# One pass over the first condition columns, the modulation on two engines, and one walk for the rank product and the first query block

## The chip, the cores and the metric

The kernel runs on one core of a Trainium2 chip. The core has five engines that follow their own instruction streams: TensorE (PE, matrix products), VectorE (DVE), ScalarE (ACT), GpSimd (POOL) and SyncE (SP, which here only issues loads). They wait for each other through semaphores. The metric is the device time in microseconds (us) of one execution; lower is better.

## The reference

One layer of a streaming encoder is computed for 256 prompt rows and 64 sample rows (320 in all), 1024 features wide, in float32. What matters here is its beginning:

```
mod = silu(c) @ w_cond + b_cond                  # (1024) @ (1024, 6144), one c per group
shift_m, scale_m, gate_m, shift_f, scale_f, gate_f = split(mod, 6)
h    = layer_norm(x) * (1 + scale_m) + shift_m
proj = h @ w_in                                  # (320, 1024) @ (1024, 8208)
qa, ka, va, ga, lra, qb, kb, vb, gate_a, gate_b = split(proj)
```

After it come a gated linear attention on qa, ka, va with a low-rank gate from lra (16 columns), a stick-breaking attention on qb, kb, vb, their merge and output product, and a mixture of 32 experts with three 2 MB weight matrices each. Eight outputs are returned.

## The kernel before

Features lie on the 128 partitions in eight pieces, k = 0 to 7, and the 320 rows along the free dimension. Every projection of `h` is made in float32r as three products per k: `h_hi` with `w_hi`, `h_lo1` with `w_hi`, `h_hi` with `w_lo`, where hi is a value rounded to float32r and lo the remainder. A block is 128 output columns: 8 k times 3 products, 24 matmuls of 320 columns each. The weights come in 2 MB chunks of 512 columns (four blocks). `projection_groups` (L65) writes the order down: `GROUPS` lists what PE makes, `DENSE` lists the chunks, each with its place in the SBUF (a slot of `ring`). Chunks of `w_in` alternate between slots 0 and 1; the first half of va has a place of its own, `extra` (EXTRA_SLOT). SP issues the loads in the order of `turn` (L445) and waits at each until the chunk that held the place before has been consumed.

For a block, ACT rounds the raw weights (`high`, L819, into `w_hi`), POOL makes the remainder in place (`rest`, L605), PE multiplies (`feat`, L1166), and ACT copies the result out of the PSUM (`take`, L741) and then rounds the block three further on. So ACT waits in `high` when a chunk has not landed, and whatever ACT has to do next waits with it.

The start: SP loads four chunks of 512 columns of `w_cond` (shift and scale of the first modulation) into slots 0, 1, 2 and `cond_slot`, each with all 1024 contraction rows, in pieces of 2 KB. PE turns `c` and the biases, then for each chunk makes its 32 small products (`cond_rows`, L1100: M = 32, N = 128, four column groups of the array), ACT copies the row block to `crow`, PE turns it (`cond_turn`, L1112), ACT copies the columns to `mod`. Between the first and the second chunk PE also turns the normalised rows (L1138 to L1147), and DVE copies these to `htmp`. Ahead of the third and the fourth chunk PE makes 6 and 10 filler products (L1104). DVE adds the biases in two steps (L1698): after chunks 0 and 2 for k = 0 to 3, after 1 and 3 for k = 4 to 7. In each step DVE modulates the even k (L1711), rounds them (L1714) and makes their remainder (L1716), ACT modulates the odd k (`modulate`, L801) and rounds them, and POOL makes their remainder (L620 to L623). PE then makes the rank product of lra (L1177, 16 output columns) k by k as these come, with a filler behind each k, and after it the blocks qa, ka, va, qb, kb, vb. Between the qb and kb blocks stand the products of the eight decay levels (`level`, L1203), for which ACT and DVE prepare the factors.

## Time and profile before

| | us |
|---|---|
| median of 3 runs (1010.43 to 1012.62) | 1011.91 |
| the profiled execution, its own time | 1012.01 |
| its span, first to last instruction | 1010.3 |
| PE busy | 918.7 (91%) |
| DVE busy | 412.4 (41%) |
| ACT busy | 275.5 (27%) |
| POOL busy | 307.6 (30%) |

The profile shows one execution. Busy time is the time in which an engine had an instruction under way; matmuls overlap, so a busy PE is not PE at its peak. In a row of the timeline the bracket names the time for which the engine had been idle before, and what ended it. Float32 matmuls appear as two records each. In the chain of waits each piece begins where the one before released it, so its pieces add up to the span.

### The profile page before, as it was taken

The page shows a single profiled execution, that of the slowest core. Times are in us where ns is not written, and L with a number is a line of the kernel's source. Part 1 is how long each engine was busy: PE and PEld are TensorE (multiplying, and loading weights), DVE is VectorE, ACT ScalarE, POOL GpSimd, SP SyncE. Part 2 cuts the span into 40 slices and gives each one's busy share as a digit, 9 for nine tenths or more (in the row PEclk, how much of TensorE's full clock was granted, in tenths as well). Part 3 has the DMA queues.
Part 4 walks back from the last instruction along what each step waited for, and adds up shares of the span by engine and source line. Part 5 has one row for each costly group of instructions (what it writes and reads, how often), then busy time and mean ns, then how long its engine had stood idle before and what let it go on. Part 6 is the DMA issues. An engine that isn't in the chain of part 4 may idle for free.

```text
span 1010.3 us, 14598 instructions
## 1 busy us (share of the span) xinstructions
PE 918.7 (91%) x5865; PEld 615.4 (61%) x5877; DVE 412.4 (41%) x890; ACT 275.5 (27%) x458; POOL 307.6 (30%) x257
## 2 busy tenths in 40 slices
PE   1899999999999999999999999999998989888895
PEld 1689999986998988998644334344343333333331
DVE  2401165516553236668954233233332232322327
ACT  1455353451766577442320000000000000000110
POOL 7465465450433344660101111111111111111204
PEclk9999999999999999999998999999999999999998
DMA  9962437539568673397598999999999999999992
GB/s 324 328 135 84 76 92 137 102 98 258 150 213 223 157 260 126 97 361 279 216 406 332 428 423 424 426 426 425 426 425 426 424 427 425 427 426 424 424 352 94
DMA packets 61549, 295.67 MB, mean 293 GB/s; under 512 B 7577, under 2 KB 9249, under 8 KB 48634
## 3 DMA queue, kind: packets, MB, share of 16 engines
q1 hardware_dynamic: 50568, 277.41, 74.4%
q10 hardware_dynamic: 4914, 9.28, 2.6%
q0 software_dynamic: 6016, 8.26, 2.4%
q8 instruction: 37, 0.61, 0.2%
q14 instruction: 14, 0.11, 0.0%
HBM read 291.55 MB, written 14.70 MB: 303 GB/s over the span
## 4 chain that ended last, share of the span: by engine, by line
PE 55%; DMA 30%; DVE 8%; ACT 3%; issue 2%; POOL 1%; SPq 0%; DVEq 0%; ACTq 0%
DMA ring<-in_w_exp_up 19%; PE bank L1528 15%; DMA ring<-in_w_in 7%; PE bank L1551 7%; PE bank L1159 6%; PE bank L1161 6%; PE bank L1160 6%; PE bank L1108 2%; DMA ring<-in_w_cond 2%; DMA cond_slot<-in_w_cond 2%; PE bank L1518 1%; DMA ring<-in_w_branch_a 1%; PE bank L1540 1%; DVE hf L2097 1%; ACT hf L1018 1%
## 5 line engine op out<-in xcount | busy, mean ns | idle before, releaser
L612 POOL TENSOR_TENSOR w_lo<-ring,w_hi 128x1024 fp32r<-128x1024 f32 x76 | 187.7, 2482 | 190.2 <-ACT w_hi L829 190.1
L1528 PE MATMUL bank<-ring,hf 128*64 128x512 f32 x992 | 220.6, 597 | 17.1 <-DMA ring<-in_w_exp_up 17.0
L1159 PE MATMUL bank<-h_hi,w_hi 128*128 128x320 f32 x576 | 182.6, 317 | 4.0 <-ACT vb L770 2.0
L1161 PE MATMUL bank<-h_hi,w_lo 128*128 128x320 f32 x576 | 178.0, 309 | 0.0
L1528 PEld LDWEIGHTS bank<-ring,hf 128*64 128x64 f32 x992 | 76.0, 138 | 158.7 <-issue 146.8
L1018 ACT ACTIVATE hf<-bank 64x512 f32<-64x512 f32 x31 | 18.2, 588 | 429.7 <-PE bank L1528 429.7
L1551 PE MATMUL bank<-ring,he 128*64 128x512 f32 x512 | 130.3, 655 | 0.7 <-DVE he L2101 0.5
L1160 PE MATMUL bank<-h_lo,w_hi 128*128 128x320 f32 x384 | 118.6, 309 | 0.0
L1159 PEld LDWEIGHTS bank<-h_hi,w_hi 128*128 128x128 f32 x576 | 108.2, 188 | 10.0 <-issue 3.7
L1161 PEld LDWEIGHTS bank<-h_hi,w_lo 128*128 128x128 f32 x576 | 108.1, 188 | 0.0
L657 POOL DMA_INDIRECT xrow<-expert_inputs,sidx x31 | 31.8, 1024 | 240.3 <-DVE sidx L2067 233.7
L2097 DVE TENSOR_TENSOR hf<-hf,bank 64x512 f32<-64x512 f32 x31 | 21.4, 690 | 200.9 <-ACT hf L1018 200.9
L829 ACT ACTIVATE w_hi<-ring 128x1024 fp32r<-128x1024 f32 x76 | 79.8, 1052 | 43.5 <-DMA ring<-in_w_in 33.3
L1551 PEld LDWEIGHTS bank<-ring,he 128*64 128x64 f32 x512 | 38.7, 150 | 69.7 <-issue 66.6
L666 POOL DMA_INDIRECT expert_rows<-ystage,sidx x30 | 30.4, 1014 | 146.4 <-DVE ystage L2082 146.4
L1160 PEld LDWEIGHTS bank<-h_lo,w_hi 128*128 128x128 f32 x384 | 72.2, 188 | 0.0
L1160 PE MATMUL bank<-oa_hi,w_hi 128*128 128x320 f32 x192 | 59.3, 309 | 0.0
L2082 DVE SCALAR_TENSOR_TENSOR ystage<-bank,share,hf 128x512 f32<-128x512 f32 x32 | 24.0, 751 | 85.9 <-issue 52.7
L1487 PEld LDWEIGHTS bank<-vcol,onehot 128*128 128x128 f32 (+1 forms) x192 | 26.7, 192 | 26.0 <-issue 23.5
L1540 PE MATMUL bank<-ident,hf 64*128 64x64 f32 x124 | 20.7, 287 | 19.1 <-DVE hf L2097 19.1
L1160 PEld LDWEIGHTS bank<-oa_hi,w_hi 128*128 128x128 f32 x192 | 36.1, 188 | 0.0
L1839 DVE SCALAR_TENSOR_TENSOR sp<-bank,ab 128x512 f32<-128x512 f32 x16 | 11.0, 688 | 52.6 <-ACT ab L910 52.6
(413 smaller groups left out, 1276.5 us busy)
## 6 DMA issues: line engine op xcount, KB each, us to landing
ring<-in_w_exp_down SPq DMA_DIRECT2D x32, 2048.0 KB, 30.1
ring<-in_w_exp_gate SPq DMA_DIRECT2D x31, 2048.0 KB, 28.3
ring<-in_w_exp_up SPq DMA_DIRECT2D x31, 2048.0 KB, 32.6
ring<-in_w_in SPq DMA_DIRECT2D x15, 2048.0 KB, 13.9
cond_slot<-in_w_cond SPq DMA_DIRECT2D x9, 2048.0 KB, 8.1
ring<-in_w_cond SPq DMA_DIRECT2D x3, 2048.0 KB, 20.4
ring<-in_w_branch_b SPq DMA_DIRECT2D x2, 2048.0 KB, 10.8
ring<-in_w_branch_a SPq DMA_DIRECT2D x2, 2048.0 KB, 10.4
```

Of the source, the lines that this page charges most:

```text
L612: pool.tensor_tensor(w_lo_of[slot][:, :, c], raw[:, :, c], w_hi[:, :, c].bitcast(F32), ALU.subtract)\
L657: pool.indirect_dma_start(out=xrow[b][:, :], out_offset=None, in_=hbuf[:, :], in_offset=bass.IndirectOffsetOnAxis(ap=sidx[r][:, 1:2], axis=0),
L666: pool.indirect_dma_start(out=ybuf[:, :], out_offset=bass.IndirectOffsetOnAxis(ap=sidx[r][:, 0:1], axis=0), in_=ystage[b][:, :], in_offset ...
L829: X.activation(w_hi[:, :, c], raw[:, :, c], ACT.Copy).then_inc(S["hi_ready"], 1)
L1018: X.activation(gs[SLOTS:P, :], bank[1][0:SLOTS, :], ACT.Silu).then_inc(S["gs_ready"], 1)
L1159: mm(b, hi[:, k, c], x_hi[:, k, :], start=(k == 0), stop=False)
L1160: mm(b, hi[:, k, c], x_lo[:, k, :], start=False, stop=False)
L1161: last = mm(b, lo[:, k, c], x_hi[:, k, :], start=False, stop=(k == KT - 1))
L1528: last = mm(bank[1][64 * q:64 * q + 64, :], xg[:, k % 4, k // 4, :], ring[s + q][:, k * FF:k * FF + FF], start=(k == 0), stop=(k == KT - 1 ...
L1540: last = nc.tensor.transpose(bank[6][:, f * SLOTS:(f + 1) * SLOTS], quarters[:, f, :], ident[0:SLOTS, 0:SLOTS])
L1551: last = mm(bank[3][64 * c:64 * c + 64, :], he[:, f, :], ring[s + 2][:, f * D + c * CB:f * D + c * CB + CB], start=(f == 0), stop=(f == FT ...
L2097: V.tensor_tensor(gs[0:SLOTS, :], gs[SLOTS:P, :], bank[1][SLOTS:P, :], ALU.mult).then_inc(S["hrow_ready"], 1)
```

## The change

The first four condition chunks become five loads by contraction rows (`FIRST_CONDS`): k = 0 and 1, 2 and 3, 4 and 5, then 6 and 7 alone, each row piece with all 2048 columns (8 KB in one piece), into slots 0, 1, 2, `cond_slot` and 6. SP waits for nothing before them, nor before the load of qa, which now goes to `extra`. PE multiplies each as it lands (`first_cond`), 512 columns wide, all into one bank; ACT copies the whole row block once, PE turns it in four pieces, ACT copies all columns at once, and DVE adds all biases in one step. The +1 of the scale goes on the biases beforehand. PE waits for POOL's last constants already before the third load and puts 7 and 2 fillers between the last three.

The modulation is divided by `ACT_K` and `DVE_MADE`: ACT modulates and rounds k = 1 and 3, then rounds the first weight block, then k = 4, 6, 7. DVE does k = 0, 2, 5, all eight remainders, and the weight remainders of the first two blocks. POOL starts its weight remainders with the third block. PE makes the rank product of k = 0 to 3, then the first query block of k = 0 to 3, then both for each of k = 4 to 7, in two banks.

Places: qa and the second half of va share `extra`; the first half of va and the second half of qb have slot 0; ka and the first half of qb slot 1; from kb on they alternate as before. POOL's clearing of the end of `kb`, which lies over `extra`, moves from behind va's fourth block to behind its eighth.

```diff
--- before.py
+++ after.py
@@ -56,7 +56,10 @@
 ROW_BANKS = (7, 2, 6)
-COND_ORDER = (0, 2, 1, 3)
+FIRST_CONDS = ((0, (0, 1)), (1, (2, 3)), (2, (4, 5)), (COND_SLOT, (6,)), (6, (7,)))
+ACT_K = (1, 3, 4, 6, 7)
+DVE_MADE = (("hi", 0), ("lo", 0), ("lo", 1), ("hi", 2), ("lo", 2), ("lo", 3), ("w_lo", 0), ("lo", 4), ("hi", 5), ("lo", 5),
+            ("lo", 6), ("lo", 7), ("w_lo", 1))
@@ -70,7 +73,7 @@
         if slot is None:
-            slot = sum(c[2] < DENSE_RING for c in chunks) % DENSE_RING
+            slot = (sum(c[2] < DENSE_RING for c in chunks) + 1) % DENSE_RING
         chunks.append((matrix, col, slot))
@@ -87,16 +90,17 @@
         if i % 4 == 0:
-            chunk(matrix, first + i * P, EXTRA_SLOT if (name, i) == ("va", 0) else None)
+            chunk(matrix, first + i * P, EXTRA_SLOT if (name, i) in (("qa", 0), ("va", 4)) else None)
             weight[0] = len(chunks) - 1
...
-    for n, c in enumerate(COND_ORDER):
-        cond(c, n)
-        turned()
+    for slot, ks in FIRST_CONDS:
+        chunk("first_cond", ks, slot)
+    groups.append(("cr", 0, "act", len(chunks) - 1))
+    groups.append(("ct", 0, "act", None))
     groups.append(("lra", 0, "act", None))
@@ -236,6 +240,7 @@
         ck = wgt
+        first_crow = wgt[0]
         ke = pd[0]
@@ -375,6 +380,8 @@
+            if i < len(FIRST_CONDS):
+                return S["proj_ready"], 1
             return S["proj_ready"], max(n for n, g in enumerate(GROUPS) if g[3] == i) + 1
@@ -434,8 +441,8 @@
                 before = [n for n in range(i) if DENSE[n][2] == DENSE[i][2]]
-                if DENSE[i][2] == EXTRA_SLOT:
-                    return freed(i - 1)
+                if i <= len(FIRST_CONDS):
+                    return 0
                 if DENSE[i][2] in OUT_SLOTS:
@@ -444,10 +451,15 @@
-                return freed(i) - (1.5 if DENSE[i][0] == "cond" and DENSE[i][2] == COND_SLOT else 0)
+                return freed(i) - (1.5 if DENSE[i][0] == "cond" else 0)
...
                 name, c0, slot = DENSE[i]
+                if name == "first_cond":
+                    dst = (cond_slot if slot == COND_SLOT else ring[slot])[:, 0:len(c0) * 4 * CB].rearrange("p (k n) -> p k n", n=4 * CB)
+                    src = a["w_cond"][0].rearrange("(k p) n -> p k n", p=P)[:, c0[0]:c0[-1] + 1, 0:4 * CB]
+                    sp.dma_start(dst, src).then_inc(arrived(i)[0], 16)
+                    continue
                 before = [n for n in range(i) if DENSE[n][2] == slot]
@@ -613,17 +625,13 @@
-            rests = [0]
+            rests = [2]
             pool.wait_ge(S["lra_hi"], 1)
...
                 .then_inc(S["lra_lo"], 1)
-            for k in range(1, KT, 2):
-                pool.wait_ge(S["h_act"], k // 2 + 1)
-                pool.tensor_tensor(h_lo1[:, k, :], htmp[k], h_hi[:, k, :].bitcast(F32), ALU.subtract)\
-                    .then_inc(S["h_pool"], 1)
             second = PROJECTIONS.index(group_index("qb", 0))
-            rest(second)
-            pool.wait_ge(S["proj_ready"], group_index("va", 3) + 1)
+            rest(second + 3)
+            pool.wait_ge(S["proj_ready"], group_index("va", 7) + 1)
             pool.memset(kb[:, :, T:T + 64], 0.0)
@@ -744,7 +752,12 @@
                 act.wait_ge(S["proj_ready"], n + 1)
-                if name == "cr":
+                if (name, i) == ("cr", 0):
+                    ins = X.activation(first_crow[:, :], src[:, :], ACT.Copy)
+                elif (name, i) == ("ct", 0):
+                    ins = X.activation(mod[:, 0:2 * KT, :].rearrange("p (m j) g -> p m j g", j=4),
+                                       src[:, :].rearrange("p (j m c) -> p m j c", j=4, m=4)[:, :, :, 0:2], ACT.Copy)
+                elif name == "cr":
                     ins = X.activation(crow[:, :], src[:, 0:P], ACT.Copy)
@@ -789,14 +802,10 @@
-            def take_cond(order):
-                for c in order:
-                    take("cr", c)
-                    take("ct", c)
-
-            take_cond(COND_ORDER[0:2])
             act.wait_ge(S["lra_in"], 48)
             X.activation(w_lra_hi[:, :, :], w_lra[:, :, :], ACT.Copy).then_inc(S["lra_hi"], 1)
+            take("cr", 0)
+            take("ct", 0)
@@ -810,10 +819,6 @@
             modulate(3)
-            take_cond(COND_ORDER[2:4])
-            act.wait_ge(S["mod_ready"], 2)
-            modulate(5)
-            modulate(7)
             act.dma_start(s0[:, :, :], a["state_gla"][0, 0].rearrange("h k v -> k h v")).then_inc(S["misc_in"], 16)
@@ -828,7 +833,10 @@
-            for n in range(3):
+            high(0)
+            for k in ACT_K[2:]:
+                modulate(k)
+            for n in range(1, 3):
                 high(n)
@@ -1097,11 +1105,9 @@
-            def cond_rows(idle=0):
+            def cond_rows():
                 b = free_bank()
-                for _ in range(idle):
-                    mm(b[:, 0:P], ident[:, :], ident[:, :], start=True, stop=True)
                 w = chunk()
@@ -1131,9 +1137,20 @@
+            def first_cond(i):
+
+                slot, ks = FIRST_CONDS[i]
+                pe.wait_ge(*arrived(i))
+                w = (cond_slot if slot == COND_SLOT else ring[slot])[:, 0:len(ks) * 4 * CB].rearrange("p (k n) -> p k n", n=4 * CB)
+                for r, k in enumerate(ks):
+                    for m in range(4):
+                        last = mm(bank[0][32 * m:32 * m + 32, :], silu_c[:, k, :], w[:, r, m * CB:m * CB + CB], start=(k == 0),
+                                  stop=(k == KT - 1), skip_group_check=True)
+                return last
+
             pe.wait_ge(S["silu_ready"], 1)
-            cond_rows()
-            cond_turn()
+            first_cond(0)
+            first_cond(1)
             pe.wait_ge(S["xn_ready"], 3)
@@ -1145,38 +1162,68 @@
             last.then_inc(S["xn_t"], 1)
-            for idle in (0, 6, 10):
-                cond_rows(idle)
-                cond_turn()
-
-            def three(b, c, hi, lo, x_hi, x_lo, first=False, ready=None):
+            pe.wait_ge(S["const_ready"], 2)
+            for i, idle in ((2, 7), (3, 2), (4, 0)):
+                last = first_cond(i)
+                idle_products(bank[2], idle)
+            close(last)
+            pe.wait_ge(S["taken_act"], 1)
+            b = free_bank()
+            for j in range(4):
+                last = nc.tensor.transpose(b[:, j * P:j * P + P], first_crow[:, j * P:j * P + P], ident[:, :])
+            close(last)
+
+            def three(b, c, hi, lo, x_hi, x_lo, ready=None):
                 for k in range(KT):
-                    if first:
-                        pe.wait_ge(S["h_pool" if k % 2 else "h_dve"], k // 2 + 1)
                     if ready:
...
                     last = mm(b, lo[:, k, c], x_hi[:, k, :], start=False, stop=(k == KT - 1))
-                    if first and k:
-                        idle_products(bank[6], 1)
                 return last
...
                 b = free_bank()
-                pe.wait_ge(S["lo_ready"], n + 1)
+                pe.wait_ge(*((S["h_dve"], DVE_MADE.index(("w_lo", n)) + 1) if n < 2 else (S["lo_ready"], n - 1)))
                 close(three(b[:, 0:T], slice((n % 4) * P, (n % 4 + 1) * P), w_hi, w_lo_of[DENSE[GROUPS[g[0]][3]][2]], x_hi, x_lo,
...
             pe.wait_ge(S["const_ready"], 2)
-            b = free_bank()
-            close(three(b[0:RANK, 0:T], slice(0, RANK), w_lra_hi, w_lra_lo, h_hi, h_lo1, first=True))
-            idle_products(bank[6], 3)
-            for i in range(4):
+            lra_bank, qa_bank = bank[g[0] % PROJ_BANKS], bank[(g[0] + 1) % PROJ_BANKS]
+            idle_products(lra_bank, 5)
+
+            def parts(b, hi, lo, k):
+
+                mm(b, hi, h_hi[:, k, :], start=(k == 0), stop=False)
+                mm(b, hi, h_lo1[:, k, :], start=False, stop=False)
+                return mm(b, lo, h_hi[:, k, :], start=False, stop=(k == KT - 1))
+
+            def rank_rows(k):
+
+                pe.wait_ge(S["h_dve"], DVE_MADE.index(("lo", k)) + 1)
+                return parts(lra_bank[0:RANK, 0:T], w_lra_hi[:, k, :], w_lra_lo[:, k, :], k)
+
+            def first_query(k):
+
+                return parts(qa_bank[:, 0:T], w_hi[:, k, 0:P], w_lo_of[EXTRA_SLOT][:, k, 0:P], k)
+
+            for k in range(4):
+                rank_rows(k)
+                idle_products(bank[6], 1)
+            pe.wait_ge(S["h_dve"], DVE_MADE.index(("w_lo", 0)) + 1)
+            for k in range(4):
+                first_query(k)
+            for k in range(4, KT):
+                last = rank_rows(k)
+                if k == KT - 1:
+                    close(last)
+                last = first_query(k)
+            close(last)
+            for i in range(1, 4):
                 feat(h_hi, h_lo1)
@@ -1367,7 +1414,7 @@
-                pe.wait_ge(S["mod_ready"], 3)
+                pe.wait_ge(S["mod_ready"], 2)
                 pe.wait_ge(S["kb_tok"], 6)
@@ -1671,6 +1718,8 @@
             ch.add(V.tensor_copy(cols[:, :], bank[7][:, 0:72]))
+            ch.done()
+            ch.add(V.tensor_scalar(cols[:, 24:32], cols[:, 24:32], 1.0, None, ALU.add))
             reciprocal(1, 0, 3)
@@ -1695,26 +1744,27 @@
-            for j in range(2):
-                dve.wait_ge(S["taken_act"], taken_count(group_index("ct", 2 + j), "act"))
-                ch.done()
-                for first in (4 * j, KT + 4 * j):
-                    ch.add(V.tensor_tensor(mod[:, first:first + 4, :], mod[:, first:first + 4, :],
-                                           cols[:, 16 + first:20 + first].unsqueeze(2).to_broadcast([P, 4, 2]), ALU.add))
-                ch.done()
-                first = KT + 4 * j
-                V.tensor_scalar(mod[:, first:first + 4, :], mod[:, first:first + 4, :], 1.0, None, ALU.add)\
-                    .then_inc(S["mod_ready"], 1)
-                dve.wait_ge(S["mod_ready"], j + 1)
-                for k in (4 * j, 4 * j + 2):
+            dve.wait_ge(S["taken_act"], taken_count(group_index("ct", 0), "act"))
+            ch.done()
+            V.tensor_tensor(mod[:, 0:2 * KT, :], mod[:, 0:2 * KT, :],
+                            cols[:, 16:16 + 2 * KT].unsqueeze(2).to_broadcast([P, 2 * KT, 2]), ALU.add).then_inc(S["mod_ready"], 1)
+            dve.wait_ge(S["mod_ready"], 1)
+            raw = ring[EXTRA_SLOT][:, :].rearrange("p (k n) -> p k n", k=KT)
+            for n, (part, k) in enumerate(DVE_MADE):
+                if part == "hi":
                     for g_, c in ((0, slice(0, SEQ)), (1, slice(SEQ, T))):
...
                     ch.done()
-                    ch.add(V.tensor_copy(h_hi[:, k, :], htmp[k]))
-                    ch.done()
-                    V.tensor_tensor(h_lo1[:, k, :], htmp[k], h_hi[:, k, :].bitcast(F32), ALU.subtract)\
-                        .then_inc(S["h_dve"], 1)
+                    last = V.tensor_copy(h_hi[:, k, :], htmp[k])
+                elif part == "lo":
+                    dve.wait_ge(*((S["h_act"], ACT_K.index(k) + 1) if k in ACT_K else (S["h_dve"], n)))
+                    last = V.tensor_tensor(h_lo1[:, k, :], htmp[k], h_hi[:, k, :].bitcast(F32), ALU.subtract)
+                else:
+                    c = slice(k * P, k * P + P)
+                    dve.wait_ge(S["hi_ready"], k + 1)
+                    last = V.tensor_tensor(w_lo_of[EXTRA_SLOT][:, :, c], raw[:, :, c], w_hi[:, :, c].bitcast(F32), ALU.subtract)
+                last.then_inc(S["h_dve"], 1)
...
                 n = TR[t]
```

## Rows read from the trace of the kernel before

**Rows 1.** The page's chain that ended last, by engine.
```profile
PE 55%; DMA 30%; DVE 8%; ACT 3%; issue 2%; POOL 1%; SPq 0%; DVEq 0%; ACTq 0%
```

**Rows 2.** Loads view: packets and rate, 600:900, then 20:35.
```profile
DMA packets 11876, 127.69 MB, mean 426 GB/s; under 512 B 3385, under 2 KB 3385, under 8 KB 4305
...
DMA packets 2867, 5.80 MB, mean 387 GB/s; under 512 B 42, under 2 KB 42, under 8 KB 2866
```

**Rows 3.** Chain of waits, 0:62: start us, us, what.
```profile
25.12 2.23 PE bank L1141 x16
...
34.98 2.23 PE bank L1104 x20
```

**Rows 4.** Timeline, 39:62: start us, us, instruction, idle before.
```profile
44.80 0.32 PE L1159 MATMUL bank<-h_hi,w_lra_hi 128*16 128x320 f32 x1 [0.97 <-DVE h_lo L1716]
...
45.92 1.04 PE L1098 MATMUL bank<-mask_sb,ident_b 128*128 128x512 bf16 x4
...
50.93 0.38 ACT L755 ACTIVATE qa<-bank 128x256 f32<-128x256 f32 x1 [4.36 <-PE bank L1161]
```

**Rows 5.** Timeline of ACT and PE, 126:177.
```profile
129.36 1.06 ACT L829 ACTIVATE w_hi<-ring 128x1024 fp32r<-128x1024 f32 x1 [6.59 <-DMA ring<-in_w_in]
...
133.02 0.39 PE L1159 MATMUL bank<-h_hi,w_hi 128*128 128x320 f32 x1 [1.46 <-POOL w_lo L612]
...
175.35 1.91 PE L1219 MATMUL bank<-pd 128*128 128x128 f32 x15 [1.50 <-DVE acc L1770]
```

**Rows 6.** Chain of waits, 62:260.
```profile
114.21 15.13 DMA ring<-in_w_in
```

**Rows 7.** Timeline of SP's issues, 11:30.
```profile
11.32 5.32 SPq L466 DMA_DIRECT2D ring<-in_w_cond  x1
...
24.31 0.37 SPq L466 DMA_DIRECT2D ring<-in_w_in  x1
...
29.94 0.37 SPq L466 DMA_DIRECT2D ring<-in_w_in  x1
```

**Rows 8.** Loads view of these issues: size, us to landing.
```profile
ring<-in_w_cond SPq DMA_DIRECT2D x1, 2048.0 KB, 20.4
...
ring<-in_w_in SPq DMA_DIRECT2D x1, 2048.0 KB, 12.8
...
ring<-in_w_in SPq DMA_DIRECT2D x1, 2048.0 KB, 16.2
```

**Rows 9.** Timeline of PE, 20:30.
```profile
20.62 3.64 PE L1108 MATMUL bank<-ring,silu_c 128*32 128x128 f32 x64 [12.24 <-DMA ring<-in_w_cond]
...
27.92 1.95 PE L1108 MATMUL bank<-ring,silu_c 128*32 128x128 f32 x64
```

**Rows 10.** Timeline of POOL, its last constant.
```profile
24.83 0.18 POOL L601 CAST q_iota<-bt 32x1 f32<-32x1 int32 x1
```

**Rows 11.** Groups by shape: busy us, mean ns, idle before.
```profile
L612 POOL TENSOR_TENSOR w_lo<-ring,w_hi 128x1024 fp32r<-128x1024 f32 x6 | 14.5, 2435 | 3.0 <-ACT w_hi L829 2.9
...
L829 ACT ACTIVATE w_hi<-ring 128x1024 fp32r<-128x1024 f32 x7 | 7.2, 1055 | 0.0
...
L842 ACT ACTIVATE la<-bank 128x512 f32<-128x512 f32 x2 | 1.2, 599 | 0.0
...
L1895 DVE TENSOR_TENSOR out_lo<-ring,w_lo 128x1024 fp32r<-128x1024 f32 x4 | 4.8, 1216 | 0.0
```

**Rows 12.** Timeline of DVE and ACT, 31:36.
```profile
31.61 0.64 DVE L1711 TENSOR_SCALAR pd<-pd,mod 128x256 f32<-128x256 f32 x2
31.68 0.93 ACT L804 ACTIVATE pd<-pd,mod 128x256 f32<-128x256 f32 x2 [0.67 <-DVE mod L1706]
...
32.65 0.49 DVE L1716 TENSOR_TENSOR h_lo<-pd,h_hi 128x320 fp32r<-128x320 f32 x1
33.02 0.92 ACT L804 ACTIVATE pd<-pd,mod 128x256 f32<-128x256 f32 x2
...
34.63 1.09 DVE L1716 TENSOR_TENSOR h_lo<-pd,h_hi 128x320 fp32r<-128x320 f32 x1
```

## The prediction

> **What bounds the kernel now.** I read the page first: TensorE (PE) is busy 91% of a span of 1010.3 us (the small table), and the chain that ended last is 55% PE and 30% DMA [rows 1]. The DMA share belongs mostly to the expert stage, which streams at 426 GB/s, against 387 GB/s for the first pieces [rows 2]; the change does not touch it. Then I read the chain of the first 62 us, where the change acts. It runs through the first condition load, four rounds of condition products with their turns and fillers [rows 3], the modulation, and the split of the first weights on POOL. From 47.1 us on PE has work without a break: the first query product (24 products in float32r, 0.147 us apart: 3.53) ends near 50.9, when ACT takes it [rows 4]. Third, I read where PE stops later: 1.46 us before the second half of the qb weights and 1.50 us before a level product [rows 5]; the former because its load, issued at 114.21, takes 15.1 us [rows 6]. The profiled execution took 1012.01 us, 1.7 us more than its span and 0.1 us above the median of 1011.91; I predict against 1012.01.
>
> So the price of the change is how much earlier the first query product ends, plus what becomes of the stops behind it. Everything in between follows PE: each later weight load waits for products, and so does SP's first expert load (L472).
>
> **First condition columns.** Removed: three of four rounds of row copy, turn and column copy, the 6 and 10 filler products (2.23 us of the chain for the 10, [rows 3]), and the split of the modulation in two steps. The bytes stay: 8.39 MB. Before, the last of these loads, issued at 11.32 [rows 7], lands 20.4 us later [rows 8], at 31.7. They now come in 8 KB pieces instead of 2 KB ones. No row shows 8 KB pieces of this matrix. Bounds: 387 GB/s, where the landing stays at 31.7, and the 426 of the expert slices [rows 2], where 21.7 us of streaming become 19.7 and it lands at 29.7. I take 418, nearer to the long pieces: 30.1. Two contraction rows then land about every 5.0 us: 15.1, 20.1, 25.1, then one row each at 27.6 and 30.1.
>
> The Trainium skill, "DMA: Bandwidth & Descriptors", section "Where 436 GB/s comes from", says that for HBM to SBUF the HBM side binds at about 358 GB/s. By that these bytes would take 23.4 us, the landing would be at 33.4 and the total 3 us above mine; the rows above already show 387 and 426, so the measurement decides and I give it no chance.
>
> The products keep their columns: 16,384 columns in all, in 512-wide pieces instead of 128-wide ones. One old group (a quarter of them) took 1.95 us, or 3.64 us right after the long wait [rows 9]; a contraction row is half such a group, so 0.97 us, at worst 1.82. The new wait for POOL's constants ends at 25.0 [rows 10]; behind it stand the third to fifth load's products, none of which can start before 25.1 anyhow. So: third load 25.15 to 27.1, seven fillers of about 0.2 us each (four take 1.04 us with their tail, [rows 4]) to 28.6, sixth row to 29.6, two fillers to 30.0, last row 30.25 to C = 31.2 (32.8 if the load lands at 31.7).
>
> After C: ACT copies a 128x512 row block, 0.60 us by L842 [rows 11]; four turns on PE, 0.6 (sixteen took 2.23, [rows 3]); the column copy and one DVE add (the scale's +1 has moved to idle time), about 0.2 each; five hand-overs of 0.02 to 0.05. That is 1.8 us, so the modulation values are ready at M = 33.0; the old first modulation starts at 31.6 [rows 12], but only with half of them.
>
> **Two engines modulate, one walk.** ACT needs 1.34 us for one k (31.68 to 33.02), DVE 1.04 for a modulated k (31.61 to 32.65) and 0.45 to 0.49 for a remainder when POOL is quiet; while POOL made one of its own, the same DVE step took 1.09 [rows 12]. POOL now does none of these until its first weight split, so I use the quiet figures. ACT: two k by M + 2.9, then the first weight block, 1.06 [rows 11], by M + 3.95. Its load queues straight behind the condition loads; before, it landed 5.4 us after them (24.31 + 12.8 = 37.1, [rows 7, 8]); now 35.5, before ACT asks at 35.9. DVE: two modulated k and four remainders, 3.9, then the weight remainder, 1.22 on DVE by L1895 instead of 2.44 on POOL [rows 11], by M + 5.2. PE has by then done four of the rank products. Left are twelve sets of three products, 0.147 us apart (four rank, eight query), 5.3 us, with the last modulated k (ACT: M + 7.9, remainder M + 8.4) in time. First query product ends at M + 10.6 = 43.6. Against 50.9: 7.3 us.
>
> Next in line, the second query block needs DVE's second remainder (ACT's block at M + 9.0, DVE done at M + 10.2) and the third POOL's (M + 10.0 + 2.4 = M + 12.4, needed at M + 14.1). Both are just in time; a miss on the first costs what it is late.
>
> **The moved loads.** The ka and va loads on SP now wait for C instead of 24.3 and 29.9, but they stand behind the qa load, which streams until about 33.6, so the engines do not run dry. ka landed 9.0 us after qa (29.94 + 16.2 = 46.1, [rows 7, 8]); now about 44.6, plus 1.4 because ACT's state load (0.52 MB) comes 7 us sooner, 46.0. ACT asks for it near 47.7 and PE could not use it before 54.2, so nothing. ACT issues the state load between two of its steps, as before. POOL's clearing of kb moves from behind va's fourth block to behind its eighth, where POOL waits for ACT's next block anyway; without that cover it would delay one split that PE needs some microseconds later, so nothing.
>
> **The extra place used twice.** qa and the second half of va share it; the second half of qb then goes into the slot of va's first half and waits for its fourth product instead of the eighth. It is issued some 15 us earlier, and lands before anyone asks. ACT asked for it at 122.8 (129.36 - 6.59) and PE at 131.6 (133.02 - 1.46) [rows 5]; with the weights there, ACT's 1.06 and POOL's 2.44 [rows 11] are done by 126.4, so the 1.46 us go and nothing takes their place. The order of the two ring slots from qb on is as before, so the 1.50 us stop at the level product and its like stay.
>
> **Sum.** 7.3 + 1.46 = 8.75; 1012.01 - 8.75 = 1003.3 us. Own range 1002.6 (landing 29.7, hand-overs shorter) to 1006.
>
> **Rivals.**
> Slow products (10%): PE is slow after long idling: the first group took 3.64 us instead of 1.95 [rows 9], and the turns right behind it are 139 ns apart (16 in 2.23) where fillers of the same width are 111 apart (20 in 2.23, [rows 3]). Together that was 1.69 + 0.45 = 2.1 us. In the new order PE waits in several short stops between C and M + 5.2. If it entered the walk as slow as that, it would lose the same again: 1005.4. Against it: a stop of 0.97 us in the old walk left the product behind it at 0.32 us [rows 4], and there are fillers; the page's granted clock is 1.00, the 2.4 GHz level, in all these stretches, so durations must tell. The Trainium skill, "TensorE: Matmul & The Clock Gate", Part 1, says that the throttled state is the default, that activity lifts it, and that the moment shifts from run to run; the slow first group agrees.
>
> A new stop for the old (6%): qb's stop goes but DVE's second remainder, the level chain or ACT takes it back: 1004.8.
>
> Gain absorbed (6%): the expert stage is paced by loads at 426 GB/s and ends when the bytes end; if its loads did not start earlier, nothing is seen, 1012. For it: DMA's 30% of the chain [rows 1]. Against: SP waits for PE's last branch product before the first of them.
>
> Slow rows (5%), the other side: equal 2 MB loads differ widely here; the qb one took 15.1 us alone [rows 6], about 140 GB/s, while the first query load followed its predecessor in 5.4. If eight-kilobyte pieces fell to that kind of rate, the walk would start later than before. At 387 the total is 1004.9; each us of later landing adds one; break-even is a landing at 38.8, or 290 GB/s. At 140 the 8.39 MB take 60 us instead of 21.7: 1043. Against: no w_cond load showed it.
>
> That the walk does not merge, because DVE's order holds PE up, would leave the old end minus the earlier M: included in the second rival.
>
> **Chances.** 70% forecast, 10, 6, 6 and 5% the rivals, the remaining 3% split. About 2 us (0.2%) is what a measurement can tell from no change. Faster: 70 + 10 + 6 + 2 = 88%; same 6%; slower 6%. The range goes down to 1001 (the own lower end without the 1.50 us level stop, should the earlier loads remove that too) and up to 1007.8 (1.6 us of later landing and the slow products together make 1007.0; the rest for a new stop).
>
> **What would show it.** Right: the last w_cond load lands near 30 and the copy of 128x512 starts near 31.2; the modulation starts near 33; ACT takes the first query block near 43.6; PE does not stop before qb's fifth block. The rest of the trace is the old one moved 8.75 us. Wrong: a landing after 32, PE stops inside the walk after the weight remainder, or a stretch between qb and the experts that is longer than before.

## The result, and the profile after

The changed kernel takes 1002.33 us (median of 4, 1001.33 to 1003.61) against 1011.17 for the kernel before beside it (median of 4, 1009.88 to 1012.62): 8.84 us less. The recorded ratio of the runs, which is not the quotient of these two medians (0.9913), is 0.9898, interval 0.9876 to 0.9919: 8.2 to 12.5 us less with its centre at 10.3. The forecast was 1003.3, by a sum of 8.75 us, with 1002.6 to 1006 as the range of the sum and 1001 to 1007.8 as the wider one; the measured median lies 0.3 us below the first and inside the second. The profiled execution took 1001.57 us, its span is 999.8, 10.5 less than before.

The page's chain by engine, which answers to [rows 1], has not changed its shape:

```profile
PE 55%; DMA 30%; DVE 8%; ACT 3%; issue 3%; SPq 0%; ACTq 0%; POOLq 0%
```

The loads of the first condition columns, by SP's timeline (start, length) for the last two issues:

```profile
4.07 0.47 SPq L461 DMA_DIRECT2D cond_slot<-in_w_cond  x1
4.59 0.99 SPq L461 DMA_DIRECT2D ring<-in_w_cond  x1
5.62 2.03 SPq L478 DMA_DIRECT2D extra<-in_w_in  x1
```

and by the loads view (size, us to landing) for the first, the last but one, the last and the qa load, with the rate from 10 to 28 us:

```profile
ring<-in_w_cond SPq DMA_DIRECT2D x1, 2048.0 KB, 12.5
...
cond_slot<-in_w_cond SPq DMA_DIRECT2D x1, 1024.0 KB, 23.7
...
ring<-in_w_cond SPq DMA_DIRECT2D x1, 1024.0 KB, 25.7
...
extra<-in_w_in SPq DMA_DIRECT2D x1, 2048.0 KB, 30.3
...
DMA packets 1425, 7.46 MB, mean 415 GB/s; under 512 B 428, under 2 KB 428, under 8 KB 546
```

The last row lands at 4.59 + 25.7 = 30.3 (forecast 30.1), qa at 35.9 (35.5). TensorE's timeline from 12 to 33 us shows the first three condition products waiting for their loads (bracket: idle before, and for what); the last two start right behind the fillers (L1106):

```profile
15.12 3.64 PE L1147 MATMUL bank<-ring,silu_c 128*32 128x512 f32 x16 [7.03 <-DMA ring<-in_w_cond]
20.25 1.92 PE L1147 MATMUL bank<-ring,silu_c 128*32 128x512 f32 x16 [1.49 <-DMA ring<-in_w_cond]
...
25.45 1.92 PE L1147 MATMUL bank<-ring,silu_c 128*32 128x512 f32 x16 [0.74 <-DMA ring<-in_w_cond]
27.53 1.46 PE L1106 MATMUL bank<-mask_sb,ident_b 128*128 128x512 bf16 x6 [0.16 <-issue]
28.92 1.06 PE L1147 MATMUL bank<-cond_slot,silu_c 128*32 128x512 f32 x8
29.92 0.60 PE L1106 MATMUL bank<-mask_sb,ident_b 128*128 128x512 bf16 x2
30.45 1.07 PE L1147 MATMUL bank<-ring,silu_c 128*32 128x512 f32 x8
```

Behind it, ACT and DVE in order of time: row copy, column copy, bias add, modulation, weight block, weight remainder, and the first query block:

```profile
31.59 0.60 ACT L756 ACTIVATE wgt<-bank 128x512 f32<-128x512 f32 x1 [8.06 <-PE bank L1147]
32.93 0.20 ACT L758 ACTIVATE mod<-bank 128x32 f32<-128x32 f32 x1 [0.74 <-PE bank L1173]
33.22 0.19 DVE L1749 TENSOR_TENSOR mod<-mod,cols 128x32 f32<-128x32 f32 x1 [7.02 <-issue]
33.51 0.93 ACT L813 ACTIVATE pd<-pd,mod 128x256 f32<-128x256 f32 x2 [0.38 <-DVE mod L1749]
...
36.25 1.06 ACT L834 ACTIVATE w_hi<-extra 128x1024 fp32r<-128x1024 f32 x1
37.34 1.22 DVE L1766 TENSOR_TENSOR w_lo<-extra,w_hi 128x1024 fp32r<-128x1024 f32 x1
...
44.75 0.36 ACT L768 ACTIVATE qa<-bank 128x256 f32<-128x256 f32 x1
```

So C = 31.5, M = 33.4. PE's last product of that block is under way from 43.85 to 44.16; ACT takes it a little late, at 44.75, because it takes the rank rows first. What PE still waits for from 34 to 260 us (in total, times, longest; the four largest) answers to [rows 4, 5]:

```profile
PE bank L1181 <- ACT vb L783: 1.9, 2, 1.6
PE bank L1201 <- DVE h_lo L1762: 1.5, 2, 1.0
PE bank L1305 <- DVE ckT L1850: 1.5, 1, 1.5
PE bank L1266 <- DVE acc L1820: 1.1, 1, 1.1
```

The qb stop on POOL (1.46) is not among them, and the level stop is 1.1 instead of 1.50. Read off the two traces, the kernel after is ahead by 6.73 us at qa's fourth block, 8.42 at qb's last block, 8.85 at kb's last, 8.83 at gtb's last block, and 10.5 at the end.

### The profile page after: what moved, and what is told of

It is laid out like the page before. It is cut to its first block, busy times and chain, and to the rows that moved or that the text cites. A ratio compares the mean times of both kernels' runs of the same rounds, so it can differ in the third digit from the quotient of the medians.

```text
span 999.8 us, 14160 instructions
## 1 busy us (share of the span) xinstructions
PE 914.5 (91%) x5649; PEld 605.8 (61%) x5661; DVE 414.0 (41%) x889; ACT 275.9 (28%) x455; POOL 297.9 (30%) x251
## 4 chain that ended last, share of the span: by engine, by line
PE 55%; DMA 30%; DVE 8%; ACT 3%; issue 3%; SPq 0%; ACTq 0%; POOLq 0%
DMA ring<-in_w_exp_up 19%; PE bank L1575 15%; PE bank L1181 7%; PE bank L1598 7%; PE bank L1183 6%; PE bank L1182 6%; DMA ring<-in_w_in 5%; DMA ring<-in_w_cond 2%; DMA expert_inputs<-hf 1%; DMA ring<-in_w_branch_a 1%; PE bank L1565 1%; DVE hf L2147 1%; PE bank L1587 1%; ACT hf L1026 1%; PE bank L1114 1%
## 5 line engine op out<-in xcount | busy, mean ns | idle before, releaser
L624 POOL TENSOR_TENSOR w_lo<-ring,w_hi 128x1024 fp32r<-128x1024 f32 x72 | 177.3, 2472 | 183.8 <-ACT w_hi L834 183.7
L1181 PE MATMUL bank<-h_hi,w_hi 128*128 128x320 f32 x568 | 179.9, 317 | 3.4 <-ACT vb L783 1.9
L1183 PE MATMUL bank<-h_hi,w_lo 128*128 128x320 f32 x568 | 175.5, 309 | 0.0
L1575 PEld LDWEIGHTS bank<-ring,hf 128*64 128x64 f32 x992 | 78.7, 138 | 155.4 <-issue 155.4
L1182 PE MATMUL bank<-h_lo,w_hi 128*128 128x320 f32 x376 | 116.1, 309 | 0.0
L834 ACT ACTIVATE w_hi<-ring 128x1024 fp32r<-128x1024 f32 x72 | 75.7, 1051 | 35.9 <-DMA ring<-in_w_in 27.2
```

The source lines that it names most:

```text
L624: pool.tensor_tensor(w_lo_of[slot][:, :, c], raw[:, :, c], w_hi[:, :, c].bitcast(F32), ALU.subtract)\
L834: X.activation(w_hi[:, :, c], raw[:, :, c], ACT.Copy).then_inc(S["hi_ready"], 1)
L1181: mm(b, hi[:, k, c], x_hi[:, k, :], start=(k == 0), stop=False)
L1182: mm(b, hi[:, k, c], x_lo[:, k, :], start=False, stop=False)
L1183: last = mm(b, lo[:, k, c], x_hi[:, k, :], start=False, stop=(k == KT - 1))
L1575: last = mm(bank[1][64 * q:64 * q + 64, :], xg[:, k % 4, k // 4, :], ring[s + q][:, k * FF:k * FF + FF], start=(k == 0), stop=(k == KT - 1 ...
```

## The experiments

Whole times scatter by several us, so the runs are told apart by points in their traces first. In the table, "mod" is where ACT's first modulation starts, "walk" the time from there to qa's fourth block, "qb" the time from qb's first block to its last, "gtb" the time of gtb's last block, "rest" from there to the end of the span. Ratios are against the kernel before, run beside them, with their intervals. Each trace is one execution.

| kernel | mod | walk | qb | gtb | rest | ratio |
|---|---|---|---|---|---|---|
| before | 31.68 | 29.81 | 33.02 | 386.73 | 623.6 | 1 |
| after | 33.51 | 21.25 | 31.32 | 377.90 | 621.9 | 0.9898 (0.9876 to 0.9919) |
| e0_after | 35.61 | 21.26 | 31.32 | 379.62 | 625.8 | 0.9907 (0.9872 to 0.9942) |
| e1_late_qb | 35.69 | 21.26 | 32.25 | 380.87 | 622.3 | 0.9917 (0.9887 to 0.9948) |
| e2_split_walk | 33.06 | 25.67 | 31.32 | 387.19 | 621.2 | 0.9909 (0.9878 to 0.9941) |
| e3_no_fillers | 32.63 | 22.42 | 31.31 | 376.98 | 622.8 | 0.9915 (0.9886 to 0.9944) |
| e4_places_only | 31.70 | 29.80 | 31.31 | 384.50 | 621.6 | 0.9993 (0.9969 to 1.0017) |
| e5_pool_splits | 34.21 | 22.46 | 31.32 | 379.63 | 621.4 | 0.9922 (0.9895 to 0.9948) |
| e6_short_pieces | 33.31 | 24.94 | 31.31 | 382.54 | 623.0 | 0.9940 (0.9919 to 0.9961) |
| e7_late_walk | 34.16 | 27.65 | 31.32 | 384.38 | 625.0 | 0.9970 (0.9951 to 0.9990) |
| e8_no_early_fillers | 33.31 | 21.26 | 31.32 | 377.59 | 621.4 | 0.9907 (0.9874 to 0.9940) |
| e9_four_late | 33.15 | 21.26 | 31.32 | 378.84 | 623.7 | 0.9906 (0.9873 to 0.9940) |
| e10_one_engine | 34.26 (DVE) | 26.91 | 31.32 | 388.13 | 626.0 | 0.9965 (0.9949 to 0.9982) |

**The changed kernel again (e0_after).** No edit.

> The changed kernel itself, in five rounds, so that the others of this chip can be set against it. My theory (the walk starts about 6.8 us sooner, the stop before qb's fifth block goes, both carried to the end): 8.5 to 9.5 us less than before, ratio about 0.991. The rival that the expert stage gives more on top (the profile of after ended 10.5 us sooner): 10 to 11 us, ratio 0.990 or less.

The gain is there again: 1003.22 us, median of 6 (the control in what follows). The trace shows what one profile of the changed kernel could not. Here the second condition group (k = 2, 3) was slow too, in TensorE's timeline:

```profile
20.42 3.64 PE L1147 MATMUL bank<-ring,silu_c 128*32 128x512 f32 x16 [2.29 <-DMA ring<-in_w_cond]
...
31.02 1.06 PE L1147 MATMUL bank<-cond_slot,silu_c 128*32 128x512 f32 x8
```

With the turns, the third group and seven fillers queued behind it, the sixth row's product starts 2.1 us later than in the profile after (28.92), and so does the modulation, though the last load landed only 0.2 us later. Why the group is slow in some executions is taken up under the rivals. The walk then takes the same 21.26 us.

**The qb load held back (e1_late_qb).** One part undone: SP waits for va's last block before it loads qb's second half.

```diff
                 if before:
                     sp.wait_ge(*consumed(before[-1]))
+                if (name, c0) == ("in", 3088 + CB):
+                    sp.wait_ge(S["proj_ready"], group_index("va", 7) + 1)
```

> Changed kernel, but the load of the second half of qb waits for va's eighth product again. My theory: PE stops before qb's fifth block again for about 1.5 us and loses about 1.7 us with the restart; gain over before falls from about 8.8 to about 7 us; everything up to va's last block stays 6.7 us ahead of before. Rival (the stop was hidden, the next late thing took its place): no change against the changed kernel within 0.5 us.

The stop is back at its place, but shorter, because this load took 14.3 us where that of before took 15.1 [rows 6]. PE's timeline and ACT's waits from 112 to 150 us:

```profile
127.73 0.39 PE L1183 MATMUL bank<-h_hi,w_hi 128*128 128x320 f32 x1 [0.70 <-POOL w_lo L626]
```

```profile
ACT w_hi L836 <- DMA ring<-in_w_in: 5.8, 1, 5.8
```

The eight qb blocks take 0.93 us more than in the changed kernel, 0.23 more than the bracket says. Before it was 33.02 - 31.32 = 1.70 for a bracket of 1.46, 0.24 more. A stop of PE costs about a quarter of a us beside its bracket in both; matmuls overlap (0.31 us each, 0.147 apart), and the first after a stop has none to lie under. The rival (no change within 0.5 us) falls. The trace is 4.5 us ahead of before at qa's fourth block, not 6.7, because the second condition group was slow here too.

**The walk split (e2_split_walk).** One part undone: all eight k of the rank product, then all eight of the first query block.

```diff
-            for k in range(4):
-                rank_rows(k)
-                idle_products(bank[6], 1)
...
+            for k in range(KT):
+                last = rank_rows(k)
+                idle_products(bank[6], 1 if k < KT - 1 else 0)
+            close(last)
+            pe.wait_ge(S["h_dve"], DVE_MADE.index(("w_lo", 0)) + 1)
+            for k in range(KT):
+                last = first_query(k)
```

> Changed kernel, but the whole rank product ahead of the first query product. My theory: the rank product ends with the last remainder, near M + 8.9, then 24 products of 0.147 us, so the first query block ends near M + 12.4 instead of M + 10.6: 1.8 us later, and the total with it. Rival (the walk is held by ACT and DVE anyway, merging gives nothing): within 0.5 us of the changed kernel.

4.4 us later, not 1.8. In the split walk PE waits for the remainders behind the weight one (39.66 and 41.09), and after that for a few us its products take 0.47 us instead of 0.31. In the timeline of PE, then in the windows view (after each window: its length, PE, PEld, DVE, ACT, POOL busy, the granted clock, DMA share, GB/s):

```profile
39.66 0.32 PE L1201 MATMUL bank<-h_hi,w_lra_hi 128*16 128x320 f32 x1 [1.63 <-DVE h_lo L1758]
...
41.09 0.32 PE L1201 MATMUL bank<-h_hi,w_lra_hi 128*16 128x320 f32 x1 [0.59 <-DVE h_lo L1758]
...
42.30 0.47 PE L1202 MATMUL bank<-h_lo,w_lra_hi 128*16 128x320 f32 x1
```

```profile
42.00:44.00 2.00, 2.00 (x8) 0.93 (x7) 1.48 (x2) 1.62 (x2) 0.30 (x1) 0.50 1.02 108
44.00:46.00 2.00, 2.00 (x13) 2.00 (x12) 0.00 (x0) 0.43 (x1) 2.00 (x1) 0.78 0.95 216
```

The granted clock is 0.50 there, the 1.2 GHz level. So in this execution the merged walk is worth the stops and also the clock that they cost. For the other five executions that is not shown: the median is 0.9 us over that of the changed kernel, and the two intervals are too wide to tell 4.4 us from none. (A further 5.8 us by vb's last block in this profile lies at vb's loads, with 4.7 us of PE waits there against 1.9; it is not in the median, 1004.09, and is not put down to the edit. It is the longest of the six executions, 1010.15.)

**No fillers (e3_no_fillers).** All 18 fillers of the start removed: 7, 2, 5 and 4 single ones.

```diff
-            for i, idle in ((2, 7), (3, 2), (4, 0)):
+            for i, idle in ((2, 0), (3, 0), (4, 0)):
...
-            idle_products(lra_bank, 5)
...
-                idle_products(bank[6], 1)
```

> Changed kernel without its 18 filler products ahead of and in the walk. My theory: the last condition row still waits for its load, so C moves by at most 0.1 us; with PE at full speed no change, within 0.4 us. Rival (slow products): without fillers PE enters the walk slow, its products stand about 0.29 us apart instead of 0.147 for some of it, and the total is 1 to 3 us later.

The fillers cost and give. The modulation starts 0.9 us sooner than in the profile after, although the second group was slow (3.64). And the walk takes 1.17 us longer; its windows:

```profile
34.00:36.00 2.00, 1.76 (x6) 0.71 (x6) 1.93 (x7) 1.97 (x5) 0.00 (x0) 0.50 1.03 224
36.00:38.00 2.00, 1.92 (x8) 0.96 (x8) 1.86 (x4) 1.97 (x5) 0.00 (x0) 0.50 1.03 165
38.00:40.00 2.00, 2.00 (x8) 2.00 (x9) 1.93 (x6) 1.94 (x6) 0.00 (x0) 0.50 1.00 150
```

In the changed kernel the same windows show 1.00. What PE did before: here it had waited 2.22 us for the first `h_lo` with nothing in it, there five fillers lay in that gap. That it costs only 1.17 us, because PE waits for DVE in part of that stretch anyway, is argued and not tested. At qa's fourth block the two effects leave 0.3 us, and the totals (1004.60, the control 1003.22) can't tell them apart.

**The places alone (e4_places_only).** The kernel before with one part of the change. Not shown below: the first two condition chunks trade their slots 0 and 1, and the load for `extra` no longer has a turn of its own.

```diff
-            chunk(matrix, first + i * P, EXTRA_SLOT if (name, i) == ("va", 0) else None)
+            chunk(matrix, first + i * P, EXTRA_SLOT if (name, i) in (("qa", 0), ("va", 4)) else None)
...
-            slot = sum(c[2] < DENSE_RING for c in chunks) % DENSE_RING
+            slot = (sum(c[2] < DENSE_RING for c in chunks) + 1) % DENSE_RING
...
-            rest(second)
-            pool.wait_ge(S["proj_ready"], group_index("va", 3) + 1)
+            rest(second + 3)
+            pool.wait_ge(S["proj_ready"], group_index("va", 7) + 1)
```

> The kernel before with one part of the change alone: qa and the second half of va share the extra place, the second half of qb goes into the slot of va's first half; the first condition stage and the walk stay as they were. Theory (the parts add up, and this one is worth the qb stop with the refill of PE's pipe behind it): ACT takes the first query block at 50.9 as before, first to last qb block 31.3 us instead of 33.0, so 1.7 us less by qb's last block and 1.7 to 2.1 by kb's last, and about 1010.1 us against 1012.0. Rival 1 (the 1.7 us belongs to the faster start, which moved the loads): 33.0 us between the qb blocks as before, no gain. Rival 2 (the level product takes it back): 31.3 between the qb blocks, but the stop at the level product grows from 1.50 us and nothing is left at kb's last block.

Its trace is that of before to 0.02 us up to qb's first block (118.83 and 118.81), and then the qb blocks take 31.31. At kb's last block it is ahead by 1.70. PE's waits from 112 to 192 us, all of them:

```profile
PE bank L1217 <- DVE acc L1768: 1.5, 1, 1.5
PE bank L1127 <- ACT ab L763: 0.2, 1, 0.2
```

So the places give 1.70 us by themselves, and nothing takes their place; both rivals fall in the trace. The ratio (0.9993, to 0.9969 at its lower end) can't show 0.17%. The level stop stays at 1.5 here, so the 0.4 us by which it is shorter in the changed kernel come with the other parts.

**POOL splits (e5_pool_splits).** One part undone: the weight remainders of the first two blocks on POOL.

```diff
-DVE_MADE = (..., ("lo", 3), ("w_lo", 0), ("lo", 4), ..., ("lo", 7), ("w_lo", 1))
+DVE_MADE = (..., ("lo", 3), ("lo", 4), ..., ("lo", 7))
...
-            rests = [2]
+            rests = [0]
...
-            pe.wait_ge(S["h_dve"], DVE_MADE.index(("w_lo", 0)) + 1)
+            pe.wait_ge(S["lo_ready"], 1)
```

> The changed kernel with one part undone: POOL makes the weight remainders of the first two blocks too (as before), DVE does only modulation and the remainders of h. Theory (the first of these remainders is the last thing that the first query product waits for: 2.44 us on POOL in place of 1.22 on DVE): the first query product starts 1.2 us later after the modulation values are ready than in the changed kernel (5.2 us there, 6.4 here) and ACT takes the block 1.2 us later; 1003.5 against 1002.3. Rival 1 (DVE is slowed too while POOL makes its remainder, as rows of before showed, 1.09 for 0.49): 2.4 us later or more. Rival 2 (PE is the bound of the walk): the same as the changed kernel.

The walk is 1.21 us longer, as the first theory had it. PE's wait for POOL, and what stood beside it on POOL and DVE:

```profile
PE bank L1201 <- POOL w_lo L624: 1.3, 1, 1.3
```

```profile
38.08 2.36 POOL L624 TENSOR_TENSOR w_lo<-extra,w_hi 128x1024 fp32r<-128x1024 f32 x1 [12.54 <-ACT w_hi L834]
...
39.37 1.43 DVE L1762 TENSOR_TENSOR h_lo<-pd,h_hi 128x320 fp32r<-128x320 f32 x1 [1.36 <-ACT h_hi L816]
```

DVE's step was slowed too (1.43 for 0.49; it ends 0.36 after POOL), but PE was not waiting for it.

**Short pieces (e6_short_pieces).** The first three loads in 2 KB pieces, as six of 1 MB.

```diff
-                    sp.dma_start(dst, src).then_inc(arrived(i)[0], 16)
+                        for r in range(2):
+                            sp.dma_start(dst.rearrange("p (m k n) -> p m k n", k=2, n=CB)[:, :, r, :],
+                                         src[:, r, :].rearrange("p (m n) -> p m n", n=CB)).then_inc((S[f"short{i}"], arrived(i)[0])[r], 16)
```

> The changed kernel with its first three loads of w_cond (6 contraction rows of 8) in pieces of 2 KB, as before, instead of 8 KB; the last two keep 8 KB. Theory (the piece sets the rate, 387 GB/s before against 415 in the changed kernel): the third of these loads lands 1.1 us later than in the changed kernel (26.4 against 25.3), the last one 1.1 us later (31.4 against 30.3), the modulation starts up to 1.0 us later where the loads are what it waits for. Rival (the rate comes from another cause, the order of the loads or what else is under way): the landings stay within 0.3 us.

A miss in part. The piece does set the rate: in 40 slices from 10 to 28 us it is near 385 GB/s and goes over 400 where the 8 KB pieces follow:

```profile
GB/s 340 366 363 371 365 378 387 387 387 387 387 382 382 396 382 396 378 391 387 387 387 396 373 391 382 387 391 387 387 382 401 469 446 419 437 382 473 328 492 382
```

But the last row lands at 30.1, no later than in the changed kernel, and the modulation starts at 33.31. Only 4.2 MB behind the first of these loads are in short pieces (0.8 us at 385 instead of 415 GB/s), so I had the size wrong; and the first had landed by 14.3, 0.8 sooner than in the profile after, which hid the rest. That was luck: the ten traces with long pieces have 14.35 to 15.64 there. The cost came elsewhere: SP needs 10.61 us to issue the six, qa's load is issued at 17.10 instead of 5.62 and lands 2.3 us later, at 38.2 (that the one is the cause of the other is read from these rows, not tested). SP's issues, and ACT's wait:

```profile
2.50 10.61 SPq L465 DMA_DIRECT2D ring<-in_w_cond  x6
...
17.10 0.63 SPq L483 DMA_DIRECT2D extra<-in_w_in  x1
```

```profile
38.19 1.06 ACT L839 ACTIVATE w_hi<-extra 128x1024 fp32r<-128x1024 f32 x1 [2.12 <-DMA extra<-in_w_in]
```

PE then waits 2.3 us for the weight remainder, its granted clock goes to 0.51 and 0.64 from 42 to 46 us, and the walk is 3.7 us longer. The total is 1007.28.

**A late walk (e7_late_walk).** 45 instead of 5 fillers ahead of the walk: `idle_products(lra_bank, 45)`.

> The changed kernel with 45 instead of 5 filler products ahead of the walk: 40 more of 0.21 us, so the rank products start about 7.3 us later and then wait for nothing; the first query product ends about 6.2 us later (near 50.2). Theory (what the start gains or loses goes to the end one for one): all later blocks to branch b's last and the end are about 6.2 us later, 1008.5 against 1002.3 for the changed kernel. Rival (the middle or the expert stage absorbs a late start, paced by its loads): under 2 us at the end, under 1004.

The walk is 6.40 us longer and begins 0.65 later, so qa's fourth block is 7.05 behind the profile after; gtb's last block is 6.48 behind, and the median, 1010.01, is 6.8 over that of the control (by the ratios 6.4). All but 0.6 us of a late start is still there at gtb, the totals show no less, and the rival falls.

**No early fillers (e8_no_early_fillers), four late ones (e9_four_late).** The lists of fillers between the condition rows become (0, 0, 0) and (0, 4, 0) instead of (7, 2, 0); the 5 and 4 stay.

```diff
-            for i, idle in ((2, 7), (3, 2), (4, 0)):
+            for i, idle in ((2, 0), (3, 0), (4, 0)):
```

> The changed kernel without the 7 and the 2 filler products between the condition rows; the 5 and the 4 of the walk stay. Theory (the early fillers only stand in the way, above all where the second condition group takes 3.64 us; the late ones hold PE's clock): the last condition product ends when its load has come, the modulation starts near 32.6 whatever the second group took, the walk takes as long as in the changed kernel (21.25 us from the first modulation to the fourth query block) at a granted clock of 1.00, so 0.9 us sooner than the profile of the changed kernel and 3.0 sooner than its second profile; total 1001.4 to 1002.3. Rival (the early fillers hold the clock too): 22.4 us from the modulation to the fourth query block, with a stretch at 0.50, and no gain over the changed kernel.

> As the one without early fillers, but with four filler products (0.21 us each) between the last two condition rows, where PE otherwise waits 1.1 us for its load. Theory (early fillers not needed for the clock): the same as without them, within 0.2 us at every step. Rival (PE loses its clock in that wait): here 21.25 us from the first modulation to the fourth query block, against 22.4 without the four.

In the first, the second group was slow again and nothing came of it, since PE has time for it before the last load:

```profile
19.77 3.31 PE L1147 MATMUL bank<-ring,silu_c 128*32 128x512 f32 x16 [1.43 <-DMA ring<-in_w_cond]
...
30.26 1.06 PE L1147 MATMUL bank<-ring,silu_c 128*32 128x512 f32 x8 [1.49 <-DMA ring<-in_w_cond]
```

Both walks take 21.26 us at a granted clock of 1.00. So in these two runs the 7 and 2 fillers were not needed, and with them the modulation came up to 2.1 us later where the second group was slow (e0, e1); the other nine hold the clock. The modulation came 0.2 to 0.4 sooner than in the profile after (the last load was waited for until 30.3 here, until 29.6 in the run without fillers, from which I had the 0.9). In the totals (1004.26 and 1004.30, the control 1003.22) the difference is not visible: no version is shown to beat the changed kernel.

**One engine modulates (e10_one_engine).** DVE makes all eight k.

```diff
-ACT_K = (1, 3, 4, 6, 7)
+ACT_K = ()
...
-            modulate(1)
-            modulate(3)
```

> The changed kernel with one part undone: DVE alone modulates and rounds all eight k and makes their remainders and the two weight remainders; ACT only rounds weights there. By the rows of the changed kernel a k is 0.64 + 0.33 + 0.45 us on DVE. Theory (DVE's sequence then sets the walk): the first weight remainder is done 6.9 us after the modulation values are ready (5.2 in the changed kernel), the last remainder of h at 12.6, the first query block ends at 13.5 instead of 10.6: 2.9 us later, and with it everything behind, near 1005.3. Rival (PE is the bound, DVE keeps ahead): under 1 us. Second rival (PE loses its clock in the longer waits, as it did without fillers): over 4 us, with a stretch at a granted clock of 0.50.

The walk is 5.65 us longer, at a granted clock of 1.00 throughout: neither 2.9 nor the lost clock. 2.07 of the further 2.75 us is one DVE step that stood still while POOL made the third weight remainder. DVE and POOL in order of time:

```profile
40.01 1.22 DVE L1763 TENSOR_TENSOR w_lo<-extra,w_hi 128x1024 fp32r<-128x1024 f32 x1
40.39 3.10 POOL L623 TENSOR_TENSOR w_lo<-extra,w_hi 128x1024 fp32r<-128x1024 f32 x1 [14.56 <-ACT w_hi L831]
41.15 2.71 DVE L1753 TENSOR_SCALAR pd<-pd,mod 128x256 f32<-128x256 f32 x2
43.90 0.33 DVE L1756 CAST h_hi<-pd 128x320 fp32r<-128x320 f32 x1
```

The step takes 0.64 elsewhere and 2.71 here; it ends 0.37 after POOL's. ACT, with no modulation to do, had rounded the third block early, and so POOL started in the middle of DVE's sequence. In the changed kernel POOL's first split starts at 43.27, 0.2 us before DVE's last step ends.

## Where the prediction was right, and which of its steps failed

The path through the start came as forecast, with its first term 0.55 us over-sized; what failed is what the prediction put at nothing behind it: the level stop and the scatter of the stages that the change does not touch.

**First condition columns: right, 0.4 us late.** Landing 30.3 for 30.1 at 415 GB/s for 418, C = 31.5 for 31.2, M = 33.4 for 33.0. The bound that I took (long pieces) was the right one, and e6 shows the two rates in one run.

**Two engines, one walk: right, 0.15 us off.** The first weight remainder ended 5.15 after M (forecast 5.2) and the block 10.75 after M (10.6), at 44.16. Against 50.9 that is 6.75 us, not the 7.3 of the sum: the term was over-sized by 0.55, three quarters of it through M. In their traces, undoing the merge costs 4.4, one engine 5.65, POOL's splits 1.2. The last two bear out the choice of quiet figures for DVE: they hold only as long as POOL is kept out of DVE's sequence.

**The extra place: right, 0.24 under-sized.** "So the 1.46 us go and nothing takes their place": 1.70 went, as the bracket leaves out the refill, and e4 shows the same 1.70 without the rest of the change.

**The level stop: wrong, 0.4 us.** "So the 1.50 us stop at the level product and its like stay" failed: 1.08 in the changed kernel, 1.14 in the control, 1.00 in e10, 1.49 in e4, near 0.5 twice in e7. The stop follows one load, the second half of the kb weights, which SP issues at qb's last block. ACT waits for it in `high`, and only behind it makes the level factors that DVE and then PE need. ACT's wait before, then the chain in the changed kernel, from ACT to the stop of PE:

```profile
166.12 1.06 ACT L829 ACTIVATE w_hi<-ring 128x1024 fp32r<-128x1024 f32 x1 [4.58 <-DMA ring<-in_w_in]
...
157.29 1.06 ACT L834 ACTIVATE w_hi<-ring 128x1024 fp32r<-128x1024 f32 x1 [4.17 <-DMA ring<-in_w_in]
...
159.54 1.97 DVE L1799 TENSOR_TENSOR pd<-pd,ka 128x640 f32<-128x640 f32 x1 [4.72 <-ACT pd L869]
...
166.51 2.02 PE L1266 MATMUL bank<-pd 128*128 128x128 f32 x16 [1.08 <-DVE acc L1820]
```

From qb's last block to that ACT row it is 14.3 us before and in e4, 13.9 in the changed kernel, and 13.7 to 14.0 in the other ten; in every trace with one such stop, the stop is this time less 12.8. So the 0.42 us are a load that took 0.4 us less. Why it does with the whole change and not with the places alone was not traced.

**The moved loads: right in price, not in time.** ka landed at 48.4, not 46.0; ACT waited 0.18 us for it and PE not at all.

**Sum.** 6.75 + 1.70 + 0.42 = 8.87, and gtb's last block is 8.83 us sooner; the forecast of 8.75 held to 0.1 us there, partly because its errors cancel, which is luck. The step that failed is the last sentence, that "the rest of the trace is the old one moved 8.75 us": behind gtb the profiled executions differ by another 1.7 us, and the centre of the ratio (10.3) lies above the sum too, which its interval holds. The prediction also counted from one execution, 1012.01, whose stretch behind gtb was 623.6, where the median beside the changed kernel is 1011.17. The range should have held this scatter at its lower end: 1001.0 came from the level stop alone.

The 1.7 us are not the change's doing as far as the runs can tell. The code behind gtb is the same in all thirteen traces, and its time goes from 621.2 to 626.0 us with no order by kernel; e4, which has the start of before, has 621.6, and the changed kernel in e0 625.8. Most of this scatter lies ahead of the experts: from gtb's last block to the first expert product that ACT copies it is 158.6 to 163.2 us, from there to the last one 433.2 to 434.1. In three traces (e0, e9, e10) TensorE's granted clock fell to 0.50 where the kernel chooses the experts, and that stage took some 5 us more. The same 13.6 us of it in e0 and in the profile after, in the windows view:

```profile
493.80:507.40 13.60, 13.60 (x69) 10.81 (x67) 6.73 (x30) 4.91 (x13) 0.99 (x2) 0.50 1.00 358
...
492.08:505.68 13.60, 11.87 (x92) 7.83 (x92) 10.06 (x47) 6.70 (x15) 0.99 (x2) 1.00 1.01 370
```

At 0.50, the 1.2 GHz level, PE gets through 69 matmuls where it gets through 92 at 1.00. In the ten other traces the clock stays at 1.00 there. Why it falls in some executions is open: in the 8 us from 105 us behind gtb's last block, at 1.00, PE was busy 7.30 us in e0 and 7.25 in the profile after. Neither before nor after shows this fall; their 1.7 us are pieces of 0.8 ahead of the experts, 0.4 in them and 0.5 behind.

**The rivals.** Slow products came, but not in the walk of the changed kernel: the second condition group took 3.3 to 3.64 us in six of eleven traces, 1.92 in the other five, after 1.4 to 2.3 us of idle time in the six and 1.4 to 1.9 in the five. It delays the modulation by up to 2.1 us with the fillers behind it, and not at all without (e3, e8). I had read the granted clock as 1.00 in such stretches, in the prediction too. That was a misreading: the traces' own list of clock changes has no entry so early, and where nothing is recorded the views print 1.00. Its first entry, to 1.00, stands at 17.6 to 19.3 us in the five traces with 1.92, ahead of the second group, and at 22.6 to 26.3 in the other six, inside that group or behind it; in the kernel before it stands at 26.0, between the first group (from 20.62, 3.64 us) and the second (from 27.92, 1.95). In e8 it stands at 22.6, inside the group, and the group took 3.31 instead of 3.64. So the slow products are products ahead of the rise of the clock, at about half the speed (3.64 against 1.92). What moves the rise from one execution to the next is not shown. The Trainium skill, "TensorE: Matmul & The Clock Gate", Part 1, says that the point at which the throttle lifts is run-variable; the two kinds agree with that. No new stop came for the old one. The gain was not absorbed, as e7 shows from the other side. Slow rows did not come: 415 GB/s.

## What to carry to other kernels

Work out a change at the start from the trace as the path from the last load to the first long unbroken run of PE, engine by engine; here that held to 0.6 us, and up to gtb what lies behind it moved with it. Fillers pay where PE would otherwise stand idle just ahead of dense work, and cost where they queue between a late product and the next; remove those first. Add to a stop's bracket the refill behind it (0.24 us here), and give the range the scatter of the stages that the change does not touch: here the granted clock alone moved one of them by 5 us from one execution to the next. Look where the record of the clock begins before reading a 1.00 as full speed.

## What the runs showed of the hardware that was not expected

DVE and POOL do not share the time when both work on the SBUF: DVE's step of 0.64 us took 2.71 and ended 0.37 us after POOL's, and one of 0.49 took 1.43 and ended 0.36 after. It reads as one waiting for the other to end; in the first case POOL's own instruction took 3.10 where it takes 2.4 alone, and it had begun 0.8 us before the end of a DVE step that was already under way. The Trainium skill, "SBUF — State Buffer", "SBUF: two separate sides", says that the two engines share a port pair as an exclusive lock, held for a whole instruction; both rows agree.

A load can also hold up the engine that issues it, but the runs give no price per load: of e6's six loads of 1 MB in 2 KB pieces the first three held SP 0.41 to 0.60 us, hardly longer than loads of 2 MB in 8 KB pieces in the changed kernel (0.41 to 0.54), the next three 2.77 to 3.28, and the two of 8 KB pieces behind them still 2.66 and 1.20. Before, the four condition loads held it 0.41, 0.70, 7.58 and 5.32. What SP waits for there no run shows; what was late in the end was the load queued behind.
